# Hybrid encoder layer on eight cores: order of the stages in the head, between w_gla_out and w_out, and in the last rows

## The edit

In `back`, the `wo` products of rows 0 to 3 are placed one `wgo` product later, and the last of them comes after the last transposes of the next piece. In `all_stages`, `vc` of blocks 4 to 7 comes directly after the `mod` of the same block and ahead of the next `ada`; blocks 0 to 3 keep their places. In the last piece, the scaling of row 5 goes from behind the sum of the last `wo` product to ahead of it. GpSimd issues three loads after the third root as before, then one after each of the next two roots, and all others after the eighth. The planning of the PSUM banks follows the new order.

```diff
--- before.py
+++ after.py
@@ -112,10 +112,10 @@
             out.append(("xb", p + 1, j // 2))
     first = [g for s in range(4) for g in rows_out(p, s)]
     for i in range(8):
-        out += [("wgo", p, 8 + i)] + first[i]
+        out += [("wgo", p, 8 + i)] + (first[i - 1] if i else [])
         if p + 1 < NP and i % 2:
             out.append(("xb", p + 1, 4 + i // 2))
-    return out
+    return out + first[7]
 
 
 def all_stages():
@@ -126,8 +126,8 @@
             out += [("xb", 0, i) for i in range(4)]
     out += [("xb", 0, 4 + i) for i in range(4)]
     for j in range(8):
-        out += [("ada", 0, j), ("mod", 0, j)] + ([("vc", 0, j - 1)] if j else [])
-    out += [("vc", 0, 7)] + [("v", 0, i) for i in range(NACC)]
+        out += [("ada", 0, j), ("mod", 0, j)] + ([("vc", 0, j - 1)] if 0 < j <= 4 else []) + ([("vc", 0, j)] if j >= 4 else [])
+    out += [("v", 0, i) for i in range(NACC)]
     rest = []
     for p in range(NP):
         f, qk = front(p)
@@ -137,6 +137,8 @@
             out += g
         out += qk + middle(p) + back(p)
         rest = [g for s in range(4, 8) for g in rows_out(p, s)] + [[("fs", p, 7), ("fy", p, 6)], [("fy", p, 7)]]
+    rest[-4].append(("fy", NP - 1, 5))
+    rest[-3].remove(("fy", NP - 1, 5))
     rest[-2] = [("fy", NP - 1, 6), ("fs", NP - 1, 7)]
     for g in rest:
         out += g
@@ -851,8 +853,10 @@
                     if p == 0 and i == 2:
                         pool.wait_ge(S["dve_set"], 1)
                         issue_head(3)
-                    elif p == 0 and i > 2:
-                        issue_head(3)
+                    elif p == 0 and i in (3, 4):
+                        issue_head(1)
+                    elif p == 0 and i == 7:
+                        issue_head(len(head))
                 elif st == "hin":
                     j, a = divmod(i, 2)
                     pool.wait_ge(S["k_sb"], 8 * p + 8)
```

## The computation

```python
mod = silu(c) @ w_ada + b_ada
shift, scale, gate = split(mod, 3)
h = rmsnorm(x, g_norm) * (1 + scale) + shift            # x: (4096, 1024) per core
z = h @ w_in
pv, pg, q, k, v, gg, a_low, mg_pool, mg_gla = split(z)
pooled = trailing-window mean of pv minus pv            # windows 2, 4, 8, 16
y_pool = (pooled @ w_pool_group, by group) * pool_scale * silu(pg)
log_a = log_sigmoid(a_low @ w_alpha_up + b_alpha) / 16
o = gla_chunked(q, k, v, log_a)                         # 4 heads, running state
y_gla = rmsnorm(o, g_gla_head) * silu(gg)
merged = sigmoid(mg_pool) * (y_pool @ w_pool_out) + sigmoid(mg_gla) * (y_gla @ w_gla_out)
y = rmsnorm(x + gate * (merged @ w_out), g_final)
```

## Where the time went without the edit

| what | value |
|---|---|
| time, median of 3 | 1269.73 us (1268.72 to 1270.2) |
| profiled execution: its time | 1269.9 us |
| profiled execution: span of the slowest core | 1267.7 us (cores 1264.5 to 1267.7) |
| TensorE busy | 1223.6 us, 97% |
| VectorE, ScalarE, GpSimd busy | 48%, 39%, 28% |
| granted TensorE clock, median of the two dies | 0.995, 0.991 |
| chain that ended last | TensorE 92%, DMA 4%, others 1% or less |
| TensorE waiting for VectorE's scaled rows in the head | 26.0 us, 2 times, 18.0 at most |
| TensorE waiting for w_ada | 3.1 us, 3 times, 1.8 at most |

### Its profile

How to read it: one execution, slowest core, us unless ns; L and a number is a source line. 1 busy time by engine, 2 the same in 40 slices (tenths; PEclk the granted TensorE clock), 3 DMA queues, 4 the chain that set the end, 5 groups by cost and what they waited for, 6 DMA issues and landing times.

```text
span 1267.7 us, 22056 instructions; the slowest of 8 cores (1264.5 to 1267.7 us)
## 1 busy us (share of the span) xinstructions
PE 1223.6 (97%) x6564; PEld 598.2 (47%) x6564; DVE 612.0 (48%) x1000; ACT 491.2 (39%) x1051; POOL 351.5 (28%) x529
## 2 busy tenths in 40 slices
PE   1899999999999999999999999999999999999997
PEld 1445554454444455454444454545444445555443
DVE  4453565446573247352565226544457324735136
ACT  3072445342154445534035344544215444542302
POOL 5000344214420045221432015421342004521043
PEclk9899999999999999999999999999999999999999
DMA  9994812796379314752178634454237931383103
GB/s 210 171 201 74 186 36 67 150 199 141 81 189 218 88 34 68 152 131 84 34 174 175 183 68 67 69 149 117 67 71 186 218 76 34 68 183 68 67 1 133
DMA packets 28751, 148.56 MB, mean 117 GB/s; under 512 B 3360, under 2 KB 3616, under 8 KB 17632
## 3 DMA queue, kind: packets, MB, share of 16 engines
q0 software_dynamic: 11376, 78.12, 36.9%
q1 hardware_dynamic: 17264, 69.04, 15.8%
HBM read 204.29 MB, written 20.97 MB: 178 GB/s over the span
## 4 chain that ended last, share of the span: by engine, by line
PE 92%; DMA 4%; issue 1%; DVE 1%; POOL 1%; ACT 0%; SPq 0%; DVEq 0%; POOLq 0%; ACTq 0%
PE ps L371 67%; PE ps L468 9%; PE ps L427 8%; DMA yp<-w_ada 2%; DMA rqk<-x 1%; PE ps L504 1%; PE ps L490 1%; PE ps L492 1%; PE ps L498 1%; DMA rw<-x 1%; PE ps L396 1%; PE ps L445 1%; PE ps L480 1%; PE ps L420 1%; PE ps L474 1%
## 5 line engine op out<-in xcount | busy, mean ns | idle before, releaser
L371 PE MATMUL ps<-hT,slot 128*128 128x512 bf16 x2944 | 652.7, 379 | 1.0 <-ACT rw L577 0.5
L371 PEld LDWEIGHTS ps<-hT,slot 128*128 128x128 bf16 x2944 | 285.5, 98 | 329.0 <-issue 2.6
L822 POOL DMA_DIRECT2D slot<-w_blocks x70 | 42.2, 603 | 405.5 <-PE ps L371 284.5
L468 PE MATMUL ps<-slot,t 128*128 128x512 bf16 x512 | 119.8, 379 | 3.1 <-POOL t L896 3.1
L371 PE MATMUL ps<-sgg,slot 128*128 128x512 bf16 x512 | 117.7, 379 | 0.0
L371 PE MATMUL ps<-yp,slot 128*128 128x512 bf16 x512 | 113.9, 379 | 0.0
L427 PE MATMUL ps<-slot,hT 128*128 128x512 bf16 x456 | 104.9, 379 | 0.0
L896 POOL TENSOR_TENSOR t<-t,tmp 128x512 bf16<-128x512 bf16 x64 | 76.0, 1187 | 100.5 <-DVE tmp L789 100.5
L701 DVE TENSOR_TENSOR rqk<-ps,rw 128x512 bf16<-128x512 f32 x64 | 44.2, 691 | 82.6 <-PE ps L371 56.2
L624 ACT ACTIVATE junkf<-yo 128x1024 bf16<-128x1024 f32 x27 | 28.4, 1052 | 140.9 <-DVE yo L801 134.3
L468 PEld LDWEIGHTS ps<-slot,t 128*128 128x128 bf16 x512 | 49.7, 98 | 64.8 <-issue 5.5
(11 more groups left out here) (129 smaller groups left out, 1315.5 us busy)
## 6 DMA issues: line engine op xcount, KB each, us to landing
slot<-w_blocks POOLq DMA_DIRECT2D x70, 1024.0 KB, 11.7
rw<-x SPq DMA_DIRECT2D x29, 512.0 KB, 8.1
yo<-x SPq DMA_DIRECT2D x27, 512.0 KB, 6.0
y<-yo SPq DMA_DIRECT2D x27, 512.0 KB, 4.9
slot<-wscr SPq DMA_DIRECT2D x12, 1024.0 KB, 5.3
rv<-x SPq DMA_DIRECT2D x4, 512.0 KB, 8.3
rqk<-x SPq DMA_DIRECT2D x4, 512.0 KB, 11.7
sgg<-w_ada POOLq DMA_DIRECT2D x4, 512.0 KB, 15.7
```

The costliest lines, as they stand in the source:

```text
L371: m = pe.matmul(bk(key), lhsT=slot[:, k, j * 128:(j + 1) * 128], rhs=rhs3[:, k, :], start=(k == 0), stop=(k == 7))
L468: m = pe.matmul(bk(key), lhsT=t1[s // 4][:, k, (s % 4) * 128:(s % 4 + 1) * 128], rhs=sl[:, k, :], start=(k == 0), stop=(k == 7))
L822: pool.dma_start(out=slots[num[(p, b)] % NSLOT][:, :, :].rearrange("p k n -> p (k n)"), in_=wb_d[WROW[b]]).then_inc(slot_in["cast", num[(p ...
```

## A guess before measuring

TensorE, busy for 97% of the span, sets the time, so only its idle time or the head and tail can be won: 3.1 + 0.9 + 0.5 = 4.5 us off 1269.7, so 1265.2 us, range 1263.2 to 1267.2.

## On the chip

The kernel needs nearly the same time, 0.33% less.

The changed kernel takes 1265.13 us in the median, against 1269.13 us for the kernel before in the same session: a ratio of 0.9967, 95% interval 0.9957 to 0.9978, 4.2 us (2.8 to 5.5) faster. In two of its eight runs, and in some runs of the experiments, one die was held up by its clock, and these are left out of every comparison: the ratio is that of the other six (1264.68 to 1265.36 us, median 1264.98) to the eight of before (1268.59 to 1270.20).

A forecast was written before the change was run, and what follows sets the result against it.

The forecast's parts named there:

- 3.1 us from the w_out products: w_out products: two products between trigger and use cover the 2.5 us chain, removing five waits for GpSimd's sums; 3.1 us off.
- 0.9 us from the tail: Tail: one 1.01 us row scaling leaves the chain between last sum and last root, beside the last product; 0.9 us off.
- 0.5 us from the head: Head: shorter pauses may keep TensorE's clock up in the channel blocks, up to 1.7 us back; 0.5 us taken.
- The hold-up of the last sum: Tail: the row scaling moved ahead may delay the last sum by about 0.1 us.
- the new order of the channel blocks gives nothing: Head, last block: the wait for VectorE's columns, some 1.4 us, is as long as the channel block removed, 1.5 us.
- earlier roots would bring forward the start and not the end: Head: loads are queued long before, the last modulation block lands at about 52.3 us regardless; TensorE begins sooner, ends no sooner.
- The hope that shorter pauses keep the clock up: Head: eight channel-block matmuls took 3.42 us at the low clock; shorter pauses might return up to 1.7 us.
- the strongest way to no gain: Later channel blocks all at low clock, 3.0 us each, and GpSimd's sums still last at the w_out products: 1270.5 us.

## Review

### Why the total was met, and which terms were off

The changed kernel took 1265.13 us for 1269.13 us before, and 1265.2 us had been forecast, as 3.1 us from the w_out products, 0.9 us from the tail and 0.5 us from the head. That the total came out this close is luck in part: two terms that were too small, in the middle and the tail, stood against one of the wrong sign in the head.

- **Main cause: TensorE no longer waits for GpSimd's sums ahead of the w_out products.** With only these products moved one later, the kernel took 1265.98 us for 1270.03 us (ratio 0.9967, 0.9953 to 0.9981), the same ratio as the whole change. The mechanism had been forecast: behind the last w_gla_out product of a half VectorE's 0.70 us, GpSimd's 1.16 us and the gaps make 2.5 us; one product of 1.73 us did not cover it, two do. TensorE had waited there five times, 3.1 us in all by the profile's idle time, and all five waits went, in every core of every profile with the move.
- **That term was sized too small: 3.1 us forecast, 3.9 us measured.** On cores without other waits, the stretch from the end of the head (the first a_low product) to the end of the last w_out product went from 1201.3 to 1197.4 us. The forecast took the profile's idle time at face value. A matmul's record lasts 379 ns while a running stream starts one every 0.22 us; a pause also breaks this overlap, which costs 0.16 us each time: 3.1 + 5 x 0.16 = 3.9. The Trainium skill, "TensorE: Matmul & The Clock Gate", sections "Single matmul latency" and "Back-to-back issue gap", gives (398 + N) / 2.4 ns for one matmul of N columns and, as the gap of an isolated matmul, N / 2.4 + 2.5 ns from start to start: 379 and 216 ns for 512 columns. The trace agrees with both. It does not agree with the about 131 ns that the second section states for a sustained stream of such matmuls: 64 of them took 13.99 us here, 219 ns each.
- **The tail, one row scaling taken off the chain behind the last product, was forecast at 0.9 us and gave 1.1 to 1.2 us.** With only the place of the row scaling changed, the time behind the last product fell from 8.2 to 7.05 us on the median core. From the last sum to the operation that the last root waits for it fell from 3.00 to 1.79 us, one full scaling from start to start, 1.2 us; the forecast took the 1.01 us that the chain showed for it. The hold-up of the last sum was allowed for, at 0.1 us; it was 0.14 us on every core (the sum starts 0.32 us behind the last product, for 0.18 before), so 1.07 us come from this piece. The time of the slowest core of this part alone (ratio 0.9992, 0.9981 to 1.0002) does not resolve it; the median of the eight cores' spans does, 1264.85 us for 1266.6.
- **In the head, the step that failed is that the new order of the channel blocks gives nothing.** It was reasoned for the last block only: the wait for VectorE's columns is as long as the channel block removed. That much held, the first a_low product still starts 3.66 us behind the last modulation product. But the same round applies to blocks 4 to 7: each next modulation product starts 3.57 us after the last one, 10.7 us for three steps, while before TensorE took 8.7 us for them. With the block order alone, the head ended at 57.4 us for 55.9 us before. In the two profiles of the whole change it ended at 56.6 and 57.8 us, so the head cost 0.7 us or more on the median core where 0.5 us had been taken off. How the 0.7 us divides between the block order and the later loads is not shown: with the loads issued later and the old block order, the head ended at 56.3 and 56.5 us.
- **That earlier roots would bring forward the start and not the end held.** With only the loads issued later, the second set of transposes came 4.4 us earlier and the first a_low product at 56.3 us, for 55.9; the kernel took 1270.42 us for 1270.03 us (ratio 1.0003, 0.9993 to 1.0013). With the block order of before, the head's end is set by the landing of w_ada.
- **The hope that shorter pauses keep the clock up did not hold.** Before, 1 of 8 cores ran the last channel blocks at 1.2 GHz (14 matmuls in 4.87 us for 3.33 us at 2.4 GHz, so 1.5 us were there to be won, on that core alone; the 3.42 us from which the forecast reckoned 1.7 us are its first eight). Over all profiles it was 4 of 40 cores in the old block order and 2 of 24 in the new one, and in the new one it cost two rounds and more: 5.07 us for 3.57, the first a_low product at 59.85 and 61.35 us. TensorE had paused 1.52 us for VectorE in each round before and while the clock was low. This is half of what had been named as the strongest way to no gain, and it happened on part of the cores; the other half, waits for GpSimd's sums that stay, did not, and it could not undo 3.9 + 1.2 us.

On the median core the differences add up: +0.7 - 3.8 - 1.2 = -4.3 us, for 4.5 us between the medians of the spans. Whether the block order costs anything in the time of the slowest core stays open: without it the change measured 1265.94 us, with it 1266.40 us on the same chip, with overlapping intervals. On the median core it does cost: with the block order alone, the median of the eight cores' spans was 1267.4 to 1268.4 us in ten runs, for 1265.85 to 1267.35 us in 23 runs of before.

### What to carry to other kernels

When a wait ends on a chain through two other engines, add up the chain (2.5 us here) and put at least that much ready work of the waiting engine behind its trigger; a pause that looks 0.4 to 0.8 us long in the idle column costs the overlap of two matmuls on top, 0.16 us. Moving a consumer right behind its producer on another engine removes work from behind the last load, but closes a round at every step; compare the round's length (3.57 us) with the pace at which the loads land (3.2 us here, where every step waited for its load) before doing it. If the round is longer, keep one independent piece of work between the two, as the order before did.

### What the runs showed that had not been expected

- **The low clock can set in between pauses of 1.52 us.** On core 6 of the second profile of the changed kernel the granted clock was 1.00 from 41 to 49 us and 0.50 from 49 to 61 us. TensorE had been busy for 4.08 us from 41 to 46 us and for 1.26 us from 46 to 49 us, and its longest pause in that time was 1.52 us. On core 6 of the first profile, with the same order of work and the same 1.52 us pauses, it stayed at 1.00. The Trainium skill, "TensorE: Matmul & The Clock Gate", section "What's actually happening", says that the default state is throttled and that activity releases the throttle. These two cores show that the same order of work can meet either level.
- **One wait that nobody touched decides among cores.** Near 527 us TensorE waits on some cores for a sigmoid of ScalarE, which stands in order behind the square of a row of the next piece that has not landed. On core 5 of the change without the block order (start, us; idle before), and under it the stretch right behind (its length, busy us of TensorE's matmuls, of its weight loads, of VectorE, ScalarE and GpSimd, then the granted clock, the DMA share and GB/s):

```profile
525.88 1.06 ACT L519 ACTIVATE rw<-rw 128x1024 bf16<-128x1024 f32 x1 [3.25 <-DMA rw<-x]
...
527.76 3.85 PE L373 MATMUL ps<-hT,slot 128*128 128x512 bf16 x11 [1.99 <-ACT t L588]
```

```profile
529.00:532.00 3.00, 3.00 (x9) 1.06 (x7) 1.51 (x4) 1.51 (x3) 0.06 (x1) 0.50 0.35 44
```

  The wait cost more than its length. On this core the stretch from the first a_low product to the end of the last product took 1201.2 us, 3.8 us more than the 1197.4 us of cores without such a wait: 2.0 us of idle time, 0.16 us of overlap, and the rest at the low clock that followed. With only the loads issued later, the core that waited 2.0 us took 1205.15 us for 1201.3, again 3.8 us more, and its clock was 0.50 there too. A core of the whole change that waited 1.6 us kept its clock and lost 1.8 us (1199.15 us).

  In the four profiles with the loads issued later in the head, the longest wait for ScalarE's sigmoids over eight cores was 1.6, 2.0, 2.0 and 1.6 us; in the four without (before, and the w_out products, the row or the block order alone) it was 0.6, 0.8, 1.0 and 0.7 us. The other runs do not settle it: the slowest core stood 1.4 to 2.2 us above the median one on average in the first four kernels and 1.5 to 1.8 us in the others. Why a change in the first 30 us should reach a load at 525 us was not tried, and it may be chance.
